# Gated recurrence of a two-block model: upper score levels added to the lower four on GpSimd, four value products per chunk, scores two chunks ahead

## What was changed

GpSimd adds parts 4 to 7 of the masked scores onto parts 0 to 3 in place, and TensorE multiplies only those four with the values. `att` has three buffers in place of two. TensorE computes the scores of chunk u+2, where it computed those of u+1, and two chunks of the next head after the last chunk of a head. The stores go from GpSimd's queue to SyncE's, whose loads are put ahead of them by two heads.

```diff
-        att, S, od = two("att", [P, NS, P]), two("S", [P, P]), two("o", [P, BANK])
+        att, S, od = [sb(f"att{u}", [P, NS, P]) for u in range(3)], two("S", [P, P]), two("o", [P, BANK])
...
             @block.sync
             def _(sp):
-                for h in range(H):
+                def load(h):
                     w, rows = h % 2, slice(h * P, (h + 1) * P)
...
+                def store(h):
+                    for n in U:
+                        sp.wait_ge(s_oc, 2 * h + n + 1)
+                        sp.dma_start(out[h * P:(h + 1) * P, n * BANK:(n + 1) * BANK], od[n][:]).then_inc(s_st[n], 16)
+                load(0)
+                load(1)
+                for h in range(H):
+                    if h + 2 < H:
+                        load(h + 2)
+                    store(h)
+                for n in U:
+                    sp.wait_ge(s_st[n], H * 16)
+
             @block.gpsimd
             def _(pool):
...
-                for h in range(H):
-                    for n in U:
-                        pool.wait_ge(s_oc, 2 * h + n + 1)
-                        pool.dma_start(out[h * P:(h + 1) * P, n * BANK:(n + 1) * BANK], od[n][:]).then_inc(s_st[n], 16)
-                for n in U:
-                    pool.wait_ge(s_st[n], H * 16)
+                for u in range(NU):
+                    o = att[u % 3]
+                    pool.wait_ge(s_m, u + 1)
+                    pool.tensor_tensor(o[:, 0:NS // 2, :], o[:, 0:NS // 2, :], o[:, NS // 2:, :], ALU.add).then_inc(s_sum, 1)
...
                     dve.wait_ge(s_lv, u + 1)
-                    if u >= 2:
-                        dve.wait_ge(s_o, u - 1)
-                    dve.tensor_tensor(att[u % 2][:], pa[u % 2][:], masks, ALU.mult).then_inc(s_m, 1)
+                    if u >= 3:
+                        dve.wait_ge(s_o, u - 2)
+                    dve.tensor_tensor(att[u % 3][:], pa[u % 2][:], masks, ALU.mult).then_inc(s_m, 1)
...
-                    pe.wait_ge(s_m, u + 1)
-                    for n in range(NS):
-                        mm = pe.matmul(o, vt[h % 2][:, c, :], att[u % 2][:, n, :], start=n == 0, stop=n == NS - 1 and c == 0)
+                    pe.wait_ge(s_sum, u + 1)
+                    for n in range(NS // 2):
+                        mm = pe.matmul(o, vt[h % 2][:, c, :], att[u % 3][:, n, :], start=n == 0, stop=n == NS // 2 - 1 and c == 0)
...
                 scores(0)
+                scores(1)
                 for u in range(NU):
                     h, c = u // NC, u % NC
                     if c < NC - 1:
                         update(u)
-                        scores(u + 1)
+                    if c < NC - 2:
+                        scores(u + 2)
                     output(u)
                     if c in (3, 4) and h + 1 < H:
                         turn(h + 1, c - 3)
                     if c == NC - 1 and h + 1 < H:
                         scores(u + 1)
+                        scores(u + 2)
```

More of the change, by code:

```diff
@@ L1853, in stage_hgrn @@
         s_x, s_qv, s_st = ([K.sem(f"hg_{n}{u}") for u in U] for n in ("x_in", "qv_in", "stored"))
-        s_z, s_ls, s_nlk, s_lf, s_b, s_nb, s_d, s_kd, s_qm, s_qb, s_k, s_e, s_eb, s_ke, s_kt, s_ktc, s_lv, s_m, s_su, s_S, s_o, s_oc = (
+        s_z, s_ls, s_nlk, s_lf, s_b, s_nb, s_d, s_kd, s_qm, s_qb, s_k, s_e, s_eb, s_ke, s_kt, s_ktc, s_lv, s_m, s_sum, s_su, s_S, s_o, s_oc = (
             K.sem(f"hg_{n}") for n in ("zero", "log1p", "neg_logk", "logf", "b", "logk_b", "diff", "ke_log", "q_scaled", "qb", "k", "exp", "e_cum",
-                                       "ke", "turned", "keT", "scores", "masked", "update", "S", "o", "o_copied"))
+                                       "ke", "turned", "keT", "scores", "masked", "level_sums", "update", "S", "o", "o_copied"))
         span = lambda t, L: t.rearrange("p (n h l) -> p n h l", h=2, l=L)
```

## What the kernel has to compute

```python
def hgrn2_mix(q_raw, f_raw, i_raw, g_raw, lower_bound, gnorm_g):
    '''HGRN2: S_t = diag(f_t) S_{t-1} + (1 - f_t) i_t^T, o_t = S_t^T q_t, chunkwise.'''
    q = jax.nn.silu(q_raw); f = lower_bound + (1.0 - lower_bound) * jax.nn.sigmoid(f_raw)
    k = 1.0 - f; log_f = jnp.log(f)
    ...
    def step(state, inp):
        qc, kc, vc, lfc = inp
        b = jnp.cumsum(lfc, axis=2)
        o_inter = jnp.einsum('bhck,bhkv->bhcv', qc * jnp.exp(b), state)
        rel = jnp.where(causal[:, :, None], b[:, :, :, None, :] - b[:, :, None, :, :], -jnp.inf)
        scores = jnp.einsum('bhik,bhjk,bhijk->bhij', qc, kc, jnp.exp(rel))
        o_intra = jnp.einsum('bhij,bhjv->bhiv', scores, vc)
        state = (jnp.exp(b_last[:, :, 0, :])[..., None] * state
                 + jnp.einsum('bhck,bhcv->bhkv', kc * jnp.exp(b_last - b), vc))
        return state, o_inter + o_intra
```

## Baseline

| | |
|---|---|
| time, median of 3 runs (lowest, highest) | 4722.94 us (4721.90, 4725.73) |
| profiled execution: its time, its span | 4715.0 us, 4713.5 us |
| busy over the span: TensorE, VectorE, ScalarE, GpSimd | 3640.6, 2189.3, 1214.5, 184.1 us |
| the recurrence: first score product, last output product | 2737.5 us, 2877.8 us from the start |
| mask multiplication, 128x1024 | 32 times, median 1216 ns |
| granted TensorE clock in the stretches of 35 us from 2772 on | 1.00 |
| first mask of the third and of the fourth head | 2812.62 us, 2848.32 us |

### One profiled run, no edit

How to read it: one execution, slowest core, us unless ns; L and a number is a source line. 1 busy time by engine, 2 the same in 40 slices (tenths; PEclk the granted TensorE clock), 3 DMA queues, 4 the chain that set the end, 5 groups by cost and what they waited for, 6 DMA issues and landing times. The chain is left out here.

```text
span 4713.5 us, 51268 instructions
## 1 busy us (share of the span) xinstructions
PE 3640.6 (77%) x17673; PEld 2893.2 (61%) x17674; DVE 2189.3 (46%) x3205; ACT 1214.5 (26%) x1833; POOL 184.1 (4%) x262
## 2 busy tenths in 40 slices
PE   7599870385848988886399878469948798999967
PEld 1488660274646777665188777357736576777755
DVE  0311116544327566775511184554433665566543
ACT  0401012135126455764310042310021110011021
POOL 1000000032010000000000000000000000000000
PEclk9799985588959999998699989777869899999988
DMA  7132212366639678996133111210010222232211
GB/s 255 60 93 71 92 36 48 136 189 171 248 138 321 233 261 281 329 338 245 54 98 94 67 63 41 79 48 27 27 63 27 80 85 80 85 88 72 98 48 41
DMA packets 414647, 578.61 MB, mean 123 GB/s; under 512 B 45213, under 2 KB 295764, under 8 KB 414420
## 3 DMA queue, kind: packets, MB, share of 16 engines
q1 hardware_dynamic: 368488, 447.43, 29.4%
q10 hardware_dynamic: 28960, 70.79, 4.2%
q0 software_dynamic: 17104, 59.17, 3.3%
HBM read 460.11 MB, written 117.19 MB: 122 GB/s over the span
## 5 line engine op out<-in xcount | busy, mean ns | idle before, releaser
L1750 DVE TENSOR_TENSOR exp_w_lo<-exp_w_raw,exp_w_hi 128x1024 fp32r<-128x1024 f32 x384 | 450.3, 1221 | 145.7 <-ACT exp_w_hi L1724 143.7
L1724 ACT ACTIVATE exp_w_hi<-exp_w_raw 128x1024 fp32r<-128x1024 f32 x384 | 382.1, 1051 | 176.2 <-DMA exp_w_raw<-in_expert_w_in 155.8
L325 PE MATMUL up_ps_psum<-hN_hi,up_wh 128*128 128x512 f32 x704 | 285.8, 406 | 69.4 <-DVE up_wl L319 39.1
L325 PE MATMUL in_ps_psum<-hN_hi,in_wh 128*128 128x512 f32 x704 | 276.4, 393 | 50.5 <-DVE in_wl L319 50.5
L327 PE MATMUL up_ps_psum<-hN_hi,up_wl 128*128 128x512 f32 x704 | 280.7, 399 | 0.0
L326 PE MATMUL up_ps_psum<-hN_lo,up_wh 128*128 128x512 f32 x704 | 280.6, 399 | 0.0
L326 PE MATMUL in_ps_psum<-hN_lo,in_wh 128*128 128x512 f32 x704 | 276.0, 392 | 0.0
L327 PE MATMUL in_ps_psum<-hN_hi,in_wl 128*128 128x512 f32 x704 | 275.6, 392 | 0.0
L325 PE MATMUL exp_up_psum<-exp_w_hi,exp_x_hi 128*128 128x512 f32 x592 | 236.3, 399 | 10.8 <-DVE exp_w_lo L1750 10.0
L326 PE MATMUL exp_up_psum<-exp_w_lo,exp_x_hi 128*128 128x512 f32 x592 | 231.8, 392 | 0.0
L327 PE MATMUL exp_up_psum<-exp_w_hi,exp_x_lo 128*128 128x512 f32 x592 | 231.7, 391 | 0.0
(11 more groups left out here) (636 smaller groups left out, 7918.6 us busy)
## 6 DMA issues: line engine op xcount, KB each, us to landing
exp_w_raw<-in_expert_w_in SPq DMA_DIRECT2D x256, 512.0 KB, 5.3
exp_w_raw<-in_expert_w_out SPq DMA_DIRECT2D x128, 512.0 KB, 6.0
up_w<-in_ffn_up SPq DMA_DIRECT2D x88, 512.0 KB
moe_rows<-zero_rows ACTq DMA_DIRECT2D x50, 512.0 KB, 2.7
ada_w<-in_ada_w SPq DMA_DIRECT2D x12, 2048.0 KB, 8.0
in_w<-in_w_in SPq DMA_DIRECT2D x44, 512.0 KB, 4.1
down_w<-in_ffn_down SPq DMA_DIRECT2D x44, 512.0 KB
exp_rows<-moe_rows POOLq DMA_DIRECT2D x39, 512.0 KB, 7.7
```

The costliest lines, as they stand in the source:

```text
L325: pe.matmul(out, r(w[0]), r(x[0]), start=start, stop=False)
L1724: act.activation(wh[:, c, :].bitcast(F32R), raw[r][:], ACT.Copy).then_inc(s_wh, 1)
L1750: dve.tensor_tensor(wl[:, c, :].bitcast(F32R), raw[r][:], wh[:, c, :], ALU.subtract).then_inc(s_wl[r], 1)
```

## A guess before measuring

In the gated recurrence, VectorE was to become the limit of the first three heads, with TensorE alone setting the last head's pace. Sum: -7 - 3 + 20 = +10 us on 4722.9, so 4733 us, range 4713 to 4744.

## Timing with the edit

New time over old: 1.0066, so slower.

| | before | after |
|---|---|---|
| time, median (lowest to highest) | 4723.45 us (4719.06 to 4732.79), 6 runs | 4756.19 us (4748.95 to 4761.19), 6 runs |
| ratio to before | | 1.0066, 95% interval 1.0053 to 1.0079 |
| the recurrence, its first load to the first load of the stage behind | 173.8 us | 196.1 us |
| first mask of a head to the first mask of the next | 35.6, 35.7, 35.7 us | 45.6, 44.9, 44.7 us |
| last head, first mask to last output product | 29.9 us | 24.8 us |

The kernel became slower by 33 us; forecast were 10. The three heads beside which VectorE prepares the next one grew by 28.2 us together, the last head gave back 5.1, the end of the stage 0.8 (from the last output copy to the next stage's first load), so the stage grew by 22.3 us. Another 9 us arose in the stage behind it.

A forecast was written before the change was run, and what follows sets the result against it.

The forecast's parts named there:

- The price of the hold: First three heads: VectorE loses 0.9 us to GpSimd's additions in each of 22 of 24 chunks, 20 us on its path.
- The direction: Whole kernel: slower, +10 us on 4722.9; chance 0.50 of slower by over 0.2%, 0.32 within 0.2%, 0.18 faster.
- the other effects in the first three heads: Fewer value products there only shorten VectorE's wait at the head boundary: 1 us per head, 3 us off.
- VectorE's wait at the head boundary: Between heads: falls from 2.95 us to the 2 us of one block of scores.
- The last head, where TensorE sets the pace: Four of eight value products removed per chunk, 0.89 us each of 8 chunks wholly on the path: 7 us off.
- The strongest other side named: GpSimd yields rather than VectorE, or both interleave cheaply; the 20 us shrink to nearly nothing, time 4713 us.

## Review

### Why the prediction was right or wrong

**Main cause.** GpSimd's additions hold up VectorE, which is the limit of the first three heads. Taking the 32 additions out of the changed kernel brought it from 4756 back to 4725 us and the stage from 196.1 to 172.2 us (most of the rest lay in the stage behind, which was 7.5 us shorter). Putting 32 additions on an unread tile into the kernel before, with its order and its eight value products (the masked scores of a chunk times its values), lengthened the stage by 20.9 us (4748 against 4724 us). VectorE's first level difference of a chunk took 1.72 us beside an addition and 0.68 us without, and its busy time rose by 20 us at an equal number of instructions. The Trainium skill, SBUF — State Buffer, Who interferes with whom, says that a VectorE instruction with two SBUF inputs contends with a GpSimd instruction that reads SBUF, and that order of issue decides who blocks; the traces agree on both, since the difference waited out an addition that had started 0.1 us earlier, and the addition took 1.64 us where VectorE was first.

**The price of the hold: right.** The prediction took 0.9 us in 22 chunks, 20 us. Measured were 20.9 us in the old order and, for the three heads of the new order, 135.2 us with additions against 112.9 us without, 22.3 us. The product was right and its factors were not: in the changed kernel the full 1.03 us or so was lost in 17 of the 24 chunks, 0.2 to 0.75 us in three more, and next to nothing in the other four.

**The direction: right, the size wrong.** It said +10 us, to 4733 with 4744 as the upper bound; measured were +33 us. The terms that failed are the one for the other effects in the first three heads, 8.9 us off, and one that it did not have, for the stage behind, 9 us.

**In the first three heads only VectorE's wait at the head boundary was to shrink, 3 us off; computing the scores two chunks ahead was put at nothing. Wrong in sign, the step that failed.** Without additions and with four value products these heads took 37.6 us each against 35.7 before, 5.9 us more in all. Two things were missed.

First, the order with the scores two chunks ahead costs time: with it and without additions, with all eight value products, the three heads took 8.6 us more than before and the kernel 4743 us (7.5 of its 19 us lie in the stage; the rest, in unchanged stages, is not explained). From there, four products in place of eight took 2.7 us off the three heads, near the 3 us forecast. With two PSUM buffers the scores two chunks ahead must wait for the mask of the present chunk, and standing ahead of the output in TensorE's order they hold up what follows; VectorE then waits for late state updates (3.2 us per head in place of 0.9, read in one head). This is read from the waits; no run had a third PSUM buffer.

Second, the gain of the fewer products was paid back in part by TensorE's clock. Without additions and with four products, at the start of a head the scores' fourteen passes took 3.10 us at a granted clock of 0.52 (near 1.2 GHz), not 1.73, so VectorE's boundary wait came to 3.7 us without additions and 4.5 to 5.3 us with them, where 2.0 was forecast. The Trainium skill, TensorE: Matmul & The Clock Gate, What's actually happening, says that the gate passes half or all of the pulses according to how busy the array has been recently. The traces agree: the clock was 0.52 after chunks in which TensorE waited for 1.4 and 1.8 us, and 1.00 in two of the three heads (0.96 in the third) of the kernel with the new order and all eight products, where TensorE was busy for 33.65 of 38.27 us (second head). Putting the new head's first scores ahead of the output that waits for its addition did not help: the wait was still 3.6 to 3.9 us and the stage 196.5 us.

**The last head, where TensorE sets the pace, was to give 7 us: mechanism right, size 5.1 us.** Masks followed each other at about 3.1 us in place of 4.0, as forecast, but only in six of the seven intervals, 5.3 us, the first grew by 0.2 us, and the very last output had to wait 1.74 us for its addition. The price per chunk was right and the number of chunks too high.

**Not in the sum: 7 to 9 us behind the stage.** The window attention, with unchanged code, took 118.7 and 116.8 us in two traces of the changed kernel against 109.6 before, because TensorE's granted clock fell to half for short stretches within it: its 544 passes there were busy for 93.9 us in the first of these traces and for 84.8 us before, while VectorE's and ScalarE's work took the same. Holding that stage back by 7.2 us took the stretches away (111.1 us besides the delay), and it took 111.1 us without the additions, 110.1 us with additions on an unread tile in the kernel before, and 111.1 us with the new head's first scores moved ahead of the output. That points to the moment at which the stage begins rather than to the work in it, and speaks against a thinner load of the recurrence that leaves the clock low long after it. It is not shown: each kernel has one trace, the changed one two. Why the changed kernel lost clock in both, and the one with the new order and eight products in part (114.8 us), stays open. Nor is a size of 9 us unusual between traces: the stages ahead of the recurrence, the same in every kernel, took between 2709.4 and 2724.0 us in the eight traces.

**The sum as measured:** +22.3 (hold, new order) +5.9 (order and clock, less the value products) -5.1 (last head) -0.8 (end of the stage) +9.0 (next stage) = +31.3 us. That this is near the 32.7 us between the medians is in part chance, since the two traced executions themselves lie 40.7 us apart. What is firm is the growth of the stage, the first four terms, which happens to be 22.3 us too: the second trace of the changed kernel repeats its 196.1 us. The strongest other side named, GpSimd yielding so that the time is 4713 us, did not come about: VectorE yielded in most chunks. Nor would 4713 us have been right without the hold: with the additions taken out the kernel took 4725.

### What to carry to other kernels

Before work is moved to GpSimd, look at what VectorE does in the same microsecond: if that reads two SBUF tensors, most of the addition is paid on VectorE (1.03 us of 1.26 here), and where VectorE is the limit the move costs more than it saves. Before a producer looks further ahead, count the buffers of what it produces: here the scores had two in PSUM, so scores two chunks ahead waited for the present mask, and what stood behind them in TensorE's order waited too. Whether a third buffer cures it was not tried. When work is taken off TensorE and it begins to wait, price its next block at the low clock too (3.10 us for the 1.73 us of the fourteen score passes), not only at the old duration.

### What the runs showed of the hardware that was not expected

- The hold is per instruction and spared those with one large SBUF input: in the changed kernel the mask (PSUM and SBUF in) took 1213 ns on average (1216 before), and the second mask of the last head took its usual 1.22 us although it began 0.36 us before an addition ended:

```profile
2884.16 1.27 POOL L1895 TENSOR_TENSOR hg_att<-hg_att 128x512 f32<-128x512 f32 x1 [6.37 <-DVE hg_att L2024]
2884.87 0.29 DVE L2030 COPY hg_S<-hg_su_psum 128x128 f32<-128x128 f32 x1 [0.79 <-PE hg_su_psum L2067]
2885.07 1.22 DVE L2024 TENSOR_TENSOR hg_att<-hg_att_psum,const 128x1024 f32<-128x1024 f32 x1
```

- A stage whose code is the same can take 109.6 us in one kernel and 118.7 us in another, through the granted clock alone (window attention; TensorE busy for 84.8 and 93.9 us, the other engines alike). A delay of 7.2 us ahead of it may have cost nothing: the kernel with it took 4759.3 us beside 4759.5 us for the changed kernel without it, on the same chip. The ratios to the kernel before, 1.0073 (1.0049 to 1.0097) and 1.0058 (1.0039 to 1.0078), leave room for the whole delay as well.
